# One projection in another PSUM place, and the sums of a key tile ahead of a token norm, in a hybrid decoder layer with expert retrieval

**Trace summary.** The page is one execution under the profiler, slowest core; times in us unless marked ns, Lnnn a source line. Parts: engine busy times, 40 slices in busy tenths (PEclk is TensorE's granted clock), DMA queues, the critical chain, the costliest instruction groups (busy, mean ns, idle before and its releaser), DMA issues.

```text
span 585.9 us, 5577 instructions; the slowest of 8 cores (579.8 to 585.9 us)
## 1 busy us (share of the span) xinstructions
PE 426.3 (73%) x1726; PEld 196.4 (34%) x1726; DVE 315.2 (54%) x778; ACT 227.9 (39%) x573; POOL 171.9 (29%) x168
## 2 busy tenths in 40 slices
PE   2999988989997776759665854756666655666665
PEld 1887875647653323334210311301211210011000
DVE  3746863333641674853764466476458448533443
ACT  4641366332341356673352234325234323422222
POOL 3011121011442342333434332623332433233210
PEclk9999999999999779888966695875855885555556
DMA  7989754433789999999999999999999999999994
GB/s 229 321 255 338 248 182 143 163 90 82 268 279 322 337 305 333 342 335 332 344 332 336 338 335 341 339 331 341 333 342 339 328 344 323 341 338 337 346 343 142
DMA packets 26301, 172.75 MB, mean 295 GB/s; under 512 B 4000, under 2 KB 4128, under 8 KB 8224
## 3 DMA queue, kind: packets, MB, share of 16 engines
q0 software_dynamic: 18432, 134.23, 68.2%
q1 hardware_dynamic: 7840, 38.17, 19.6%
HBM read 171.86 MB, written 0.52 MB: 294 GB/s over the span
## 4 chain that ended last, share of the span: by engine, by line
DMA 42%; PE 30%; DVE 14%; ACT 7%; issue 5%; POOL 0%; SPq 0%; POOLq 0%; DVEq 0%; ACTq 0%
DMA rows<-in_table,expert 38%; PE out_ps L761 7%; PE out_ps L886 7%; DVE rows L1385 5%; PE wide_ps L761 3%; DMA wq_late<-in_wq 2%; PE turn_ps L729 2%; PE wide_ps L781 2%; DVE conv L1163 1%; PE turn_ps L853 1%; DMA x_t<-in_x_t 1%; PE turn_ps L798 1%; PE wide_ps L821 1%; PE wide_ps L737 1%; ACT act_out L1074 1%
## 5 line engine op out<-in xcount | busy, mean ns | idle before, releaser
L886 PE MATMUL out_ps<-rows,diag 128*64 128x512 f32 x512 | 198.6, 873 | 123.6 <-ACT diag L1077 123.4
L1385 DVE CUSTOM_DVE_ANT_0 rows<-rows,h 128x1024 f32<-128x1024 f32 x128 | 156.1, 1225 | 139.9 <-DMA rows<-in_table,expert 138.0
L675 POOL DMA_INDIRECT rows<-in_table,expert x128 | 141.3, 1104 | 263.2 <-PE out_ps L886 238.5
L1072 ACT ACTIVATE act_out<-act_in 128x1 f32<-128x1 f32 x128 | 26.1, 204 | 240.3 <-DVE act_in L1385 239.9
L886 PEld LDWEIGHTS out_ps<-rows,diag 128*64 128x64 f32 x512 | 34.2, 174 | 253.1 <-ACT diag L1077 244.9
L1077 ACT ACTIVATE diag<-ident_dup,act_out 128x64 f32<-128x64 f32 x128 | 44.8, 350 | 4.1
L1074 ACT ACTIVATE act_out<-act_out,gate 128x1 f32<-128x1 f32 x128 | 38.0, 297 | 4.3
L680 POOL TENSOR_TENSOR group_r<-group_r,minus_half 128x8 f32<-128x8 f32 x11 | 21.0, 1905 | 53.2 <-DVE group_r L1203 53.2
L761 PE MATMUL out_ps<-w_hi,x_hi 128*128 128x512 f32 x56 | 24.4, 435 | 12.3 <-DVE w_kv_lo L1268 10.6
L761 PE MATMUL out_ps<-w_kv_lo,x_hi 128*128 128x512 f32 x56 | 23.2, 415 | 0.0
L761 PE MATMUL out_ps<-w_hi,x_t_lo 128*128 128x512 f32 x56 | 23.1, 413 | 0.0
(11 more groups left out here) (196 smaller groups left out, 559.8 us busy)
## 6 DMA issues: line engine op xcount, KB each, us to landing
wq_pair<-in_wq SPq DMA_DIRECT2D x3, 2048.0 KB, 10.4
w_conv<-in_w_conv SPq DMA_DIRECT2D x5, 1024.0 KB, 13.5
w_kv<-in_w_kv SPq DMA_DIRECT2D x8, 512.0 KB, 10.9
x_tok<-in_x_tok SPq DMA_DIRECT2D x8, 512.0 KB, 13.8
w_out<-in_w_out SPq DMA_DIRECT2D x1, 4096.0 KB, 16.0
wq_late<-in_wq SPq DMA_DIRECT2D x2, 2048.0 KB, 14.4
x_t<-in_x_t SPq DMA_DIRECT2D x4, 512.0 KB, 11.7
w_q<-in_w_q SPq DMA_DIRECT2D x1, 2048.0 KB, 18.8
```

The lines of the kernel that those rows point to most:

```text
L675: pool.indirect_dma_start(rows[b][:], None, table, bass.IndirectOffsetOnAxis(ap=expert[:, g:g + 1], axis=0)).then_inc(gathered[b], 16)
L886: last = pe.matmul(sum_place(g // SLOTS, half), diag[g % DIAGS][:], rows[ROW_PLACE[g]][:, D + half * HALF:D + (half + 1) * HALF], start=Fa ...
L1072: then(act.activation(at, act_in[:, g % SLOTS:g % SLOTS + 1], ACT.Gelu))
L1385: dve.tensor_tensor_reduce(out=row[:, 0:D], in0=row[:, 0:D], in1=h2[g // SLOTS][:], scale=1.0, scalar=0.0, op0=ALU.mult, op1=ALU.add, accu ...
```

**Timings so far.**

- device time, median of 3 runs: 595.72 us
- device time, lowest and highest: 594.37 us, 611.82 us
- span of the profiled execution, slowest core (core 7): 585.9 us
- spans of the 8 cores in the profile: 579.8 to 585.9 us
- TensorE busy: 426.3 us (73%)
- VectorE busy: 315.2 us (54%)
- ScalarE busy: 227.9 us (39%)
- GpSimd busy: 171.9 us (29%)
- DMA moved: 172.75 MB, mean 295 GB/s
- median granted TensorE clock, cores 0 to 3 and 4 to 7: 0.794 and 0.782

**Reference program.**

```python
D_MODEL = 1024; SEQ = 1024; DA_HEADS = 4; DA_HEAD = 64; RMS_EPS = 1e-6

def hybrid_mixer(h, w_in, ...):              # h = rmsnorm(x)
    z = h @ w_in
    q, k, v, cf_a, cf_gate, sc_b, sc_c, sc_x = jnp.split(z, [...], axis=-1)
    q = rmsnorm(q.reshape(b, s, DA_HEADS, 2, DA_HEAD), q_norm_g)
    k = rmsnorm(k.reshape(b, s, DA_HEADS, 2, DA_HEAD), k_norm_g)
    v = v.reshape(b, s, DA_HEADS, DA_VDIM)
    a = rmsnorm(diff_attention(q, k, v, lam), subln_g) * (1.0 - lam_init)
    u = silu(group_layernorm(causal_depthwise_conv(cf_a * sigmoid(cf_gate), cf_dw) + cf_dw_b, ...))
    c = sc_b * causal_depthwise_conv(sc_c * sc_x, sc_w)
    return jnp.concatenate([a, u, c], axis=-1) @ w_out

def peer(h, wq, keys, u_tab, v_tab):
    # top 16 of 128^2 experts for each of 8 heads of each token, then
    act = gelu(einsum("thkd,td->thk", u_tab[eid], xc))
    return einsum("thk,thkd->td", g * act, v_tab[eid])

x = x + hybrid_mixer(rmsnorm(x, norm1_g), ...)
x = x + peer(rmsnorm(x, norm2_g), ...)
```

**Modification.** Two things. The values of tile 3 are written to a W place, not to V: the list deals out W1, which is free, and every later W job of the kernel falls on the other W place than before, in the same order. V then goes from the values of tile 2 straight to the keys of tile 4. And in the list of steps the key sums of tile 3 stand ahead of the token step 3 (token squares of tiles 6 and 7 on ScalarE, their mean on VectorE, the inverse root on GpSimd).

```diff
@@ -168,7 +168,7 @@
     steps += keys_of(2) + [("token_rms", 1), ("short",), ("turn_q",), ("key_sums", 2), ("key_norm", 2)]
     steps += values_of(2) + [("ln_mean",), ("value_out", 2), ("split_x", 4), ("token_rms", 2)]
     steps += values_of(3) + [("turn_k", 2), ("ln_var",), ("value_out", 3)]
-    steps += keys_of(3) + [("split_x", 5), ("token_rms", 3), ("key_sums", 3), ("key_norm", 3)]
+    steps += keys_of(3) + [("split_x", 5), ("key_sums", 3), ("token_rms", 3), ("key_norm", 3)]
@@ -251,7 +251,7 @@
     places = {"W": 2, "T": 2, "K": 1, "V": 1}
     special = {("key", 1): "V", ("value", 0): "W", ("value", 1): "W", ("key", AHEAD[0]): "V", ("value", AHEAD[0]): "K",
-               ("key", LATE[1]): "W", ("key", LATE[2]): "T", ("value", LATE[0]): "W"}
+               ("key", LATE[1]): "W", ("value", 3): "W", ("key", LATE[2]): "T", ("value", LATE[0]): "W"}
```

**Predicted.** It took one chain over TensorE, ScalarE and VectorE to bound the kernel at 78 to 101 us, with gathers filling the rest. Minus 1.9 us at the first scores, carried to the end: 595.7 - 1.9 = 593.8 us, range 591.0 to 597.0.

**Effect.** The edit saved 0.68% of the run time.

| | before | after |
|---|---|---|
| device time, median of 4 runs, first measurement | 595.75 us | 591.97 us (591.37 to 592.28) |
| ratio, after to before, with 95% interval | | 0.9932 [0.9903, 0.9961] |
| the same in a second measurement, medians of 31 and 8 runs | 587.8 us | 585.56 us |
| ratio there | | 0.9966 [0.9952, 0.9980] |
| span of the profiled execution, slowest core | 585.9 us | 590.1 us |

A forecast was written before the change was run, and what follows sets the result against it.

The forecast's parts named there:

- The wait for the bank: Before value tile 3: TensorE's 1.73 us wait for bank V goes, but the LayerNorm part moves only some 0.5 us.
- The order: Key tile 3 on ScalarE: squares begin 2.6 us earlier; behind VectorE's split of x tile 5, the reduction 1.9 us earlier.
- The token step's later end: Token squares on ScalarE: still finish near 94.8 us, output weights' load issued at the same time, so no cost.
- One for one to the end: From the first scores on: minus 1.9 us carried by TensorE-bound attention and by the gathers to the end, 593.8 us.
- the rival: At the gathers: earlier start meets other loads, shift is lost, end comes 2 us later at 597.7 us; no separate chance given.

The follow-up runs named there:

- the change with the filler: Four useless matmuls added to the changed kernel in TensorE's 0.94 us wait ahead of the turning of key tile 3; 593.93 us, beside 595.28 us before.

**Why the prediction was right in sign and range, and what it left out.**

**What it said and what came.** The prediction put the change at 1.9 us faster, 593.8 us, between 591.0 and 597.0. The first measurement gave 591.97 us against 595.75 us, inside the range and on the forecast side, but with 4.0 us (2.3 to 5.8) about twice the size; a second measurement, with more runs, gave 2.0 us (1.2 to 2.8) from 587.8 us. The range reached 2.8 us below the forecast and 3.2 us above it, more than the forecast gain itself, so that the time lay inside it says little about the mechanism; the steps are judged one by one.

**The main cause.** The first scores start 2.0 us earlier, on all eight cores in both traces of the changed kernel: 24.3 us instead of 26.3 us behind a marker ahead of the change. With only the order changed they start 1.45 us earlier and the kernel is 1.4 us faster (0.5 to 2.3); with only the place changed they start 0.5 us earlier, and the kernel is not measurably faster (0.8 us slower, from 0.1 us faster to 1.6 us slower). At the first scores the two parts add up to the whole, 1.45 + 0.5 = 2.0 us. So having the key sums ahead of the token step on ScalarE is most of the gain. That the place adds to it in the time is not shown: the mean of the eight cores' spans fell by the same 1.9 us with the order alone and with both parts.

**The wait for the bank: right.** The prediction said that TensorE's wait of 1.73 us before value tile 3 goes, but that only 0.5 us of it gets through, since VectorE takes up the mean for the LayerNorm's variance behind its token step. VectorE took it up 0.51 us earlier, and ScalarE's copy of the value tile came at 90.70 instead of 91.22 us, both counted in the time of the trace before.

**The order: right.** It said that the key squares can start 2.6 us earlier and that VectorE's split of x tile 5 lets 1.9 us through. The squares started 2.60 us earlier, the reduction 2.02 us. In the kernel before, the two token squares took ScalarE 2.1 us while key tile 3 was ready for its squares; that is what a list that the engine goes through in order costs here. The Trainium skill (TensorE: Matmul & The Clock Gate, Architectural detail) calls the queues of ScalarE and VectorE strictly first in, first out, while TensorE's can pull a weight load ahead of matmuls. The trace agrees for ScalarE: key tile 3 was complete at 91.8 us, and its squares began at 94.82, behind the token squares.

**The token step's later end: right.** It said that this costs nothing, as the token squares finish when they did. The load of the output weights, which is issued behind them, went out at 94.97 instead of 95.01 us.

**One for one to the end: right, as far as the runs reach.** It said that attention and the gathers carry the shift to the end; its rival was that the gathers lose it and the kernel ends near 597.7 us. With 18 matmuls of no use ahead of the turning of key tile 3, in the changed kernel, the turning came 4.3 us later and the kernel took 598.3 us, against 593.9 us with only four that fill a wait: 4.4 us more, though without an interval. On the four cores of that chip that had the higher granted clock, the mean spans of the two are 4.6 us apart, give or take 1.1. So the rival did not come.

**What it missed: TensorE's clock.** The sum took the stretch behind the turning as unchanged. In the kernel before, TensorE waited 1.32 us ahead of the turning and 1.04 us behind it, and during the second wait its granted clock fell from 1.00 to 0.50 on four of eight cores, until about 3 us later; the first scores then took 2.05 instead of 1.10 us, and those cores reached their first expert product 1.5 us later than the others (56.5 against 55.0 us behind the first scores). With the first wait filled by matmuls of no use, or taken away by the order alone, the clock fell on none of eight cores in either trace. With the place alone the first wait grew to 2.4 us and it fell on six of eight, which may be why that half gains nothing by itself. In the whole change 0.94 us are left: no core in one trace, three of eight in another. So a term of 0 to 1.5 us, by core and by execution, was missing beside the 1.9 us.

**What the clock is worth in the time is not shown.** Filling the wait in the kernel before made it 0.4 us faster, with an interval from 1.2 us faster to 0.6 us slower; the mean of its cores' spans fell by 0.35 us, give or take 0.4, where four cores of eight with 1.5 us each would make 0.75 us. The shift of 2.0 us and a clock that falls on fewer cores make 2.0 to 3.5 us; the first measurement's interval (2.3 to 5.8 us) overlaps that, the second's (1.2 to 2.8) too. Why the first came out at the upper side stays open; it rests on four runs of the changed kernel and three of the one before, and in its one trace, of the changed kernel, the gathers ran some 6 us slower than in all the others.

**What to carry to other kernels.**

Where a chain goes from engine to engine, ask of each freed wait what stands next in the list of the engine behind it: here 1.73 us of a freed bank gave 0.5 us, and moving 2.1 us of work that nobody waited for yet out of the way on ScalarE gave 1.45 us by itself. A step that lets TensorE run ahead into a longer wait may bring nothing: with the place alone the wait grew from 1.3 to 2.4 us, the clock fell on six cores and no gain was left in the time. So bring forward what ends that wait as well. And two traces of different executions are compared by stretches from a marker, not by their spans: here the spans grew by 4.2 us while the time fell, because the two traces came from measurements with different levels.

**What the runs showed of the hardware.**

- TensorE's granted clock fell from 1.00 to 0.50 in the second of two waits of only 1.3 and 1.0 us with 0.6 us of work between them (with 0.94 instead of 1.3 us, on two cores only during the scores behind it), and whether it fell differed from core to core and from one execution to the next: 0 of 16 cores without the first wait, 3 of 16 with 0.94 us, 4 of 8 with 1.3 us, 6 of 8 with 2.4 us. Each count is of one or two executions, so that it falls more often after a longer wait is suggested and not shown. It cost 1.4 to 1.7 us on the way to the first expert product, and 2.3 us on the one core on which it fell ahead of the turning; nearly all of that lies between the first scores and the second. The Trainium skill (TensorE: Matmul & The Clock Gate, What's actually happening) says that the number of matmuls at the lower clock differs from run to run of one kernel; it says so of the start of a kernel. The traces show such a difference for a fall in the middle of one: the changed kernel has it on no core in one execution and on three in another.
- The same kernel before took 595.75, 587.8 and 595.28 us in three measurements, the second and the third on different chips. In the first one's trace of the changed kernel the gathers were slower, 431.8 to 435.1 us from first expert product to end against 425.6 to 429.4 us. In the third it was TensorE on half of the chip: in the traces of the two changed kernels cores 0 to 3 had a lower granted clock than cores 4 to 7 ahead of the gathers already, as core 0 against core 4 of the change with the filler:

```profile
80.00:110.00 30.00, 28.96 (x116) 23.12 (x116) 14.64 (x35) 18.84 (x32) 6.95 (x6) 0.86 0.50 167
```

```profile
80.00:110.00 30.00, 28.67 (x131) 22.06 (x130) 16.02 (x39) 19.76 (x35) 6.96 (x6) 1.00 0.46 166
```

At 0.86 core 0 had its first expert product 85.4 us behind the marker, core 4 at 1.00 after 79.3 us. A difference of 2 us between kernels can be read only beside runs on the same chip.
